# Samples share the prompt's weights in layer 0 and layer 1's in-projection; pages move to layer 1's second half; a sample tail follows

## What was changed

In layer 0, and in layer 1's in-projection, the samples are now columns 512 to 519 of the prompt's pieces, so their 16 weight panels of the two in-projections and 38 of layer 0's out-projection and ConvFFN are not loaded separately. Layer 1's out-projection and ConvFFN go back to 512 columns, and the pages run beside them (the first 8 key groups beside layer 1's in-projection), as does the samples' memory cross-attention of layer 1. After the prompt's output, the samples pass layer 1's out-projection and ConvFFN alone (`tail_samples`), with 38 weight panels streamed through `sring`. Of the diff's 2,400 lines, the core:

```diff
-S_AT = [2, 2] + [3] * 6 + [4] * 9 + [5] + [3] * 5 + [2] + [0] * 8 + [4, 3, 2, 2, 1]
-S_POS = 37
+MIX_POS, IN_POS, LAST_POS = 24, 32, 48
+S_AT = {12: 1, 13: 1, 14: 1, 15: 1, 17: 1, 18: 1, 19: 1, 20: 1, 21: 1, 22: 1, 23: 1, 24: 1, 25: 1, 26: 1, 27: 1, 28: 1}
 KV_STEPS = 9 * 7 + 23
-KV_AT = [1] * 8 + [1, 1, 1, 0] * 3 + [1] * 4 + [1] * 8 + [1, 1, 1, 0] * 4 + [1] * 8 + [1, 1, 1, 0] * 3 + [1] * 8 + [1, 0] * 4 + [1] * 12 + [1] * 4
+KV_AT = {IN_POS + 4: 2, LAST_POS: 2}
+KV_AT.update({IN_POS + i: 1 for i in range(5, 12)})
+KV_AT.update({LAST_POS + i: 1 for i in range(1, 76)})
+M_AT = {LAST_POS + i: 1 for i in range(65, 76)}
+M_STEPS = 11
+S_PANELS = 54
...
+            def tail_samples():
+
+                pe.wait_ge(s_mix, 2)
+                pe.wait_ge(B4.free, B4.n)
                 pe.wait_ge(B6.free, B6.n)
                 for m in range(4):
-                    rows(16 + m, mixS, 8 + m)
+                    rows(16 + m, mixS, m)
                     if m:
-                        sums(7 + m)
...
+                        sums(m - 1)
+                sums(3)
+                column_sums("ms1", (s_sq, 2), sq8)
+                pe.wait_ge(s_h, 1)
                 for u in range(22):
-                    rows(20 + u, hS, 12 + u)
+                    rows(20 + u, hS, 4 + u)
                     if u:
-                        sums(11 + u)
...
+                        sums(3 + u)
+                sums(25)
                 pe.wait_ge(s_act, 1)
                 for m in range(4):
                     for kc in range(3):
-                        rows(42 + 3 * m + kc, actS, 34 + m, 8 * kc, 8 if kc < 2 else 6, kc == 0, kc == 2)
+                        rows(42 + 3 * m + kc, actS, 26 + m, 8 * kc, 8 if kc < 2 else 6, kc == 0, kc == 2)
...
             mem_kv(0)
             in_projection_gla()
+            cursor.pos = MIX_POS
             mem_prompt(0)
-            cursor.pos = S_POS
-            out_projection(0, PROMPT)
-            ffn(0, PROMPT)
+            out_projection(0, FULL)
+            ffn(0, FULL)
+            cursor.pos = -8
             mem_kv(1)
+            cursor.pos = IN_POS
             in_projection()
+            sb_prompt()
+            mem_prompt_sb()
+            cursor.pos = LAST_POS
+            out_projection(1, PROMPT)
+            ffn(1, PROMPT)
+            banks_read(0, 1, 2, 3)
+            for t in range(TT):
+                for q in range(2):
+                    tr_unit(BY[q], ("y", t, q), [(P * a, xT[:, 4 * q + a, P * t:P * t + P]) for a in range(4)])
             for _ in kv_steps:
                 assert False
-            sb_prompt()
-            mem_prompt_sb()
-            out_projection(1, FULL)
-            ffn(1, FULL)
...
+            for _ in memory_steps:
+                assert False
+            tail_samples()
...
             def sample_source(r):
 
-                if r < 16 or r >= 54:
...
+                if r < 16:
+                    return mem_cache("cache_mem_v" if r % 8 >= 4 else "cache_mem_k", r // 8, r % 4)
                 if r < 20:
-                    return wo[0][:, :, PCOL * (r - 16):PCOL * (r - 16) + PCOL]
+                    return wo[1][:, :, PCOL * (r - 16):PCOL * (r - 16) + PCOL]
...
             def k_pages(n):
                 if n < 2:
-                    sp.wait_ge(s_free[n], 18)
+                    panel_read(sp, 4 + n)
                 else:
                     sp.wait_ge(k_used, n - 1)
+                if n == KGROUPS:
+                    sp.wait_ge(r_done, SBH)
                 pages("cache_sb_k", kring, k_in, n)
...
+            for r in range(16, S_PANELS):
+                sample_panel(r)
```

More of the change, by code:

```diff
@@ L371, in shaped, with count_dense, use @@
             return ap if cols == PROMPT else ap.rearrange("p (c n) -> p c n", c=2)
-        def dense_uses(l, stage, i):
[L377 to L390, removed]
+        OUT_COLS = (FULL, PROMPT)
+        def count_dense():
+            uses, n = {}, [0, 0, 0, 0]
+            def use(l, stage, i, b):
+                n[b] += 1
+                uses[l, stage, i] = n[b]
+            for l in range(2):
+                for b in range(4):
+                    use(l, "mem", b, b)
+                for i in range(12):
+                    if i == 4 and l == 0:
+                        for b in range(4):
+                            use(l, "v", b, b)
+                    use(l, "in", i, dense_bank(i, FULL))
+                if l:
+                    for b in range(4):
+                        use(l, "v", b, b)
+                for i in range(KD):
+                    use(l, "out", i, dense_bank(i, OUT_COLS[l]))
+                for i in range(68):
+                    use(l, "ffn", i, dense_bank(i, OUT_COLS[l]))
+            return uses
+        USES = count_dense()
+        def dense_uses(l, stage, i):
+            return USES[l, stage, i]
         def half_src(l, j, h):
@@ L543, in token_panel @@
                                           start=(first and h == 0 and a == 0 and x is src[0]), stop=(last_ and h == 3 and a == 1))
+                    for a, xs_ in ((0, src), (1, src[0:1])) if samples_bank else ():
+                        for x in xs_:
+                            last = mm(PS[0:NB, samples_bank.b, :], x[:, k0 + h, SEQ:TOK], parts[:, n % 2, a, :],
+                                      start=(first and h == 0 and a == 0 and x is src[0]), stop=(last_ and h == 3 and a == 1))
                     done(n, last)
@@ L554, in slot @@
             def slot(r):
-                pe.wait_ge(s_in[r % 4], 16 * (r // 4 + 1))
-                return sring[r % 4]
+                pe.wait_ge(s_in[slot_of(r)], 16 * (use_of(r) + 1))
+                return sring[slot_of(r)]
             def rows(r, src, n, k0=0, nk=None, first=True, last_=True):
                 nk = nk or src.shape[1]
[L562 to L565, removed]
+                if first and n >= 2:
+                    pe.wait_ge(s_rcopy, n - 1)
                 w = tiles8(flat2(slot(r)))
@@ L640, in mem_heads, with mix_samples @@
                         c = NB * h + 4 * half
-                        last = mm(PS[:, 6, c:c + 4], om2[:, half, P * h:P * h + P], selm[:, h, half, :], start=True, stop=True)
-                last.then_inc(B6.full, 1)
-            def samples():
-                column_sums("ms0", (s_sq, 1), sq8)
-                yield
-                pe.wait_ge(s_h, 1)
-                pe.wait_ge(gd_in, 32)
-                B6.put(pe, "s_gd")
-                for k in range(KD):
-                    last = mm(PS[0:GR, 6, 0:NB], wgd[:, k, :], hS[:, k, 0:NB], start=(k == 0), stop=(k == KD - 1))
-                last.then_inc(B6.full, 1)
-                yield
-                rows(0, hS, 0)
-                yield
-                rows(1, hS, 1)
-                sums(0)
-                yield
-                rows(2, hS, 2)
-                sums(1)
+                        last = mm(PS[:, B.b, c:c + 4], om2[:, half, P * h:P * h + P], selm[:, h, half, :], start=True, stop=True)
+                last.then_inc(B.full, 1)
+            def mix_samples():
+                for q in (2, 3):
+                    pe.wait_ge(dense_free[dense_bank(q, FULL)], dense_uses(0, "in", q))
+                tr_unit(B6, ("kS", 0), [(P * j, zT[:, 2 + j, SEQ:TOK]) for j in range(2)])
                 yield
@@ L719, in samples @@
                     for b in range(NB):
[L720 removed]
+                        last = mm(PS[:, 6, NB * h + b:NB * h + b + 1], SS[o:o + 64, b, j, :], qS[o:o + 64, j, b:b + 1], start=True, stop=True)
                 last.then_inc(B6.full, 1)
+                yield
+                column_sums("os", (s_sq, 1), sq_s[:, 0:32])
+                yield
+                for g in range(4):
+                    if g == 0:
+                        pe.wait_ge(mq_ok, 4)
+                    query_rows(0, zS(8, 12), g)
+                    yield
+                score_columns(0)
                 yield
@@ L791, in samples, with memory_samples @@
-                yield
-                rows(64, hS, 45)
-                sums(44, True)
-                yield
-                queries(1, zS[:, 8:12, :], 3)
-                yield
-                sums(45, True)
-                yield
+            def memory_samples():
+                pe.wait_ge(mqs_ok, 1)
+                pe.wait_ge(k_used, 64)
+                for g in range(4):
+                    query_rows(1, mqS, g)
+                    yield
                 score_columns(1)
@@ L866, in after_piece @@
             def after_piece():
-                at(cursor.pos)
+                pos = cursor.pos
+                for _ in range(steps_at(S_AT, pos)):
+                    next(mix_steps)
+                for _ in range(steps_at(KV_AT, pos)):
+                    next(kv_steps)
+                for _ in range(steps_at(M_AT, pos)):
+                    next(memory_steps)
                 cursor.pos += 1
-            def mid_piece():
-                if 0 < cursor.pos < 24:
-                    at(cursor.pos - 1, 1)
```

(184 more changed lines are left out.)

1052 lines of the change are left out of this document (357 added, 695 removed).

## What the kernel has to compute

```python
def layer_tail(x, tok, mq, mk, mv, q_norm, w_o, g_ffn, conv_prev, w_up, conv_w, conv_b, w_down):
    mqn = rmsnorm(mq.reshape(B, L, MEM_HEADS, MEM_HEAD_DIM), q_norm)
    m_out = mem_attend(mqn, mk, mv).reshape(B, L, MEM_WIDTH)
    x = x + jnp.concatenate([tok, m_out], axis=-1) @ w_o            # "out-projection"
    y, conv_new = conv_ffn(rmsnorm(x, g_ffn), conv_prev, w_up, conv_w, conv_b, w_down)
    return x + y, conv_new

x = x_prompt                                     # (1, 512, 1024)
for i in range(DEPTH):                           # DEPTH = 2
    h = rmsnorm(x, norm_mix[i])
    if i % 2 == 0:
        tok, mq, S = gla_mixer(h @ w_in_gla[j], w_gate_up[j], b_gate[j], gla_out_norm[j], None)
    else:
        tok, mq, k, v = sb_mixer(h @ w_in_sb[j], sb_bias[j], None, None)
    mk, mv = mem_kv(mem_prompt, mem_norm[i], w_mem_kv[i], mem_k_norm[i])
    x, c = layer_tail(x, tok, mq, mk, mv, ...)

x = x_sample                                     # (8, 1, 1024)
for i in range(DEPTH):
    h = rmsnorm(x, norm_mix[i])
    if i % 2 == 0:
        tok, mq, S = gla_mixer(h @ w_in_gla[j], ..., state_gla[j])
    else:
        past_k = cache_sb_k[j][page_table].reshape(db, n_pages * 128, SB_HEADS, SB_HEAD_DIM)
        past_v = cache_sb_v[j][page_table].reshape(db, n_pages * 128, SB_HEADS, SB_HEAD_DIM)
        tok, mq, k, v = sb_mixer(h @ w_in_sb[j], sb_bias[j], past_k, past_v)
    x, c = layer_tail(x, tok, mq, cache_mem_k[i], cache_mem_v[i], ..., state_ffn_conv[i], ...)
```

## Baseline

| | before |
|---|---|
| time, median of three runs | 1767.99 us |
| profiled execution, span | 1768.1 us |
| TensorE matmul busy | 1589.8 us (90%) |
| weight load busy | 1227.4 us (69%) |
| VectorE, ScalarE, GpSimd busy | 756.9, 621.2, 543.9 us |
| moved by DMA | 325.96 MB, mean 184 GB/s |
| chain that ended last | PE 73%, DVE 10%, DMA 5%, ACT 5% |

### Profiler output for the unedited kernel

The page is one execution under the profiler, slowest core; times in us unless marked ns, Lnnn a source line. Parts: engine busy times, 40 slices in busy tenths (PEclk is TensorE's granted clock), DMA queues, the critical chain, the costliest instruction groups (busy, mean ns, idle before and its releaser), DMA issues.

```text
span 1768.1 us, 25282 instructions
## 1 busy us (share of the span) xinstructions
PE 1589.8 (90%) x9377; PEld 1227.4 (69%) x9377; DVE 756.9 (43%) x1056; ACT 621.2 (35%) x1057; POOL 543.9 (31%) x464
## 2 busy tenths in 40 slices
PE   6679989986697998999999978999888999999997
PEld 4456656663475765767666656665578999999996
DVE  2460031124376867667776786006433221221221
ACT  2411233223224441444234343236433442342341
POOL 1211222210042332333333334330013444444443
PEclk9887998877798999999999989998999999999999
DMA  8564898643253888998997888641002233332322
GB/s 254 162 219 133 272 354 270 208 156 133 95 190 121 262 280 291 310 328 263 323 339 231 300 276 275 220 161 48 0 25 72 76 92 96 96 96 79 90 84 89
DMA packets 288755, 325.96 MB, mean 184 GB/s; under 512 B 13814, under 2 KB 205952, under 8 KB 288436
## 3 DMA queue, kind: packets, MB, share of 16 engines
q1 hardware_dynamic: 145800, 215.89, 36.6%
q10 hardware_dynamic: 140512, 100.67, 18.7%
q0 software_dynamic: 2320, 7.78, 1.2%
HBM read 315.48 MB, written 8.99 MB: 184 GB/s over the span
## 4 chain that ended last, share of the span: by engine, by line
PE 73%; DVE 10%; DMA 5%; ACT 5%; issue 3%; SPq 2%; POOL 1%; ACTq 0%; DVEq 0%; POOLq 0%
PE PS L526 49%; PE PS L542 4%; PE PS L569 2%; PE PS L485 2%; PE PS L839 2%; DMA wring<-w_ffn_up 2%; PE PS L475 2%; DVE scr L2037 1%; DVE hl_r L2044 1%; DVE prod L2311 1%; SPq L1272 1%; PE PS L587 1%; DVE scr L2316 1%; DMA vring<-cache_sb_v 1%; ACT parts L1469 1%
## 5 line engine op out<-in xcount | busy, mean ns | idle before, releaser
L1396 POOL TENSOR_TENSOR parts<-wring,parts 128x512 fp32r<-128x512 f32 (+1 forms) x400 | 519.0, 1299 | 1168.4 <-ACT parts L1469 1168.2
L526 PE MATMUL PS<-hh_r,parts 128*128 128x260 f32 (+1 forms) x2880 | 721.4, 339 | 20.9 <-DVE hl_r L2044 11.8
L526 PEld LDWEIGHTS PS<-hh_r,parts 128*128 128x128 f32 x2880 | 495.7, 192 | 113.6 <-issue 57.2
L1469 ACT ACTIVATE parts<-wring 128x512 fp32r<-128x512 f32 (+1 forms) x400 | 248.1, 622 | 840.6 <-PE PS L526 697.0
L526 PE MATMUL PS<-hl_r,parts 128*128 128x260 f32 (+1 forms) x1440 | 463.3, 334 | 0.0
L526 PEld LDWEIGHTS PS<-hl_r,parts 128*128 128x128 f32 x1440 | 276.1, 192 | 27.1 <-issue 1.7
L526 PE MATMUL PS<-E_r,parts 128*128 128x260 f32 (+1 forms) x1584 | 265.5, 328 | 4.4 <-issue 2.4
L526 PEld LDWEIGHTS PS<-E_r,parts 128*128 128x128 f32 x1584 | 230.4, 192 | 44.4 <-issue 20.9
L2311 DVE TENSOR_TENSOR prod<-kring,PS 128x1024 f32<-128x1024 f32 x128 | 150.1, 1214 | 30.4 <-DMA kring<-cache_sb_k 30.4
L2316 DVE TENSOR_REDUCE scr<-prod 128x16 f32<-128x1024 f32 x128 | 149.7, 1212 | 0.0
L2527 DVE TENSOR_TENSOR xT<-xT,PS 128x512 f32<-128x512 f32 (+1 forms) x64 | 44.2, 690 | 202.0 <-PE PS L526 202.0
(11 more groups left out here) (305 smaller groups left out, 1465.5 us busy)
## 6 DMA issues: line engine op xcount, KB each, us to landing
vring<-cache_sb_v SPq DMA_DIRECT2D x256, 256.0 KB, 4.1
kring<-cache_sb_k SPq DMA_DIRECT2D x256, 256.0 KB, 4.2
wring<-w_ffn_up ACTq DMA_DIRECT2D x88, 512.0 KB, 5.3
wring<-w_ffn_down ACTq DMA_DIRECT2D x16, 1024.0 KB, 5.6
kring<-w_ffn_up SPq DMA_DIRECT2D x12, 1024.0 KB, 10.2
vring<-w_ffn_up SPq DMA_DIRECT2D x10, 1024.0 KB, 9.3
wring<-w_in_gla ACTq DMA_DIRECT2D x8, 1024.0 KB, 6.6
wring<-w_out ACTq DMA_DIRECT2D x8, 1024.0 KB, 5.3
```

What stands on the lines that cost most here:

```text
L526: last = mm(PS[:, bank + c, 0:w], parts[:, q, a, P * k:P * k + P], x[:, k0 + kk, o:o + w], start=(q == 0 and k == 0 and a == 0 and x is sr ...
L1396: gp.tensor_tensor(part_as(n, 1, src, w), src, part_as(n, 0, src, w), ALU.subtract).then_inc(wlo_ok, 1)
L1469: return fn(dst, src, ACT.Copy)
```

## Expected

It took the kernel before as bound in turn by DMA (sample panels, then pages with TensorE 95% busy) and TensorE alone. Terms -95, -116, -15, +128, +125 summed to +27, 1795 us; predicted 1790, 8 in 10 between 1730 and 1845.

## Measured

The kernel now needs 2.2% more time.

The kernel after the change takes 1807.53 us (median of four runs, 1800.13 to 1816.96), against 1771.83 us before in runs taken beside it: a ratio of 1.0225 (95% interval 1.0178 to 1.0272); the two medians by themselves give 1.020. So it is slower by some 2%, 36 to 40 us. Every ratio here leaves out runs over 1.5% above the fastest of their kernel, which are four of the ten in one experiment. The profiled execution spans 1815.0 us, against 1768.1 before, so the profiles are 47 us apart: the profile after is of the slowest of the four runs, so its stages show some 10 us more than the medians.

The account below looks back on a forecast made before the run.

Parts of the forecast that it names:

- the direction: Whole kernel: slower by over 0.5%, chance 0.58; faster by over 0.5% 0.27, within 0.5% 0.15.
- first stage: Start to layer 0's out-projection: 54 sample panels leave; prompt's pieces, GLA chain and cross-attention remain, 385 us (-95).
- the separate tail: After the prompt's output: 38 panels, 39 MB at 327 GB/s, 119 us, plus short chains, 125 us (+125).
- layer 0's out-projection and ConvFFN: 520 columns without pages should cost what layer 1's did, 450 us instead of 566 (-116).
- Layer 1's half with pages: Layer 1's out-projection and ConvFFN: 173 MB at 298 to 310 GB/s, 578 us (+128).
- In-projection and stick-breaking: Between layer 1's memory keys and out-projection: loses nearly all pages, gains 8 columns, 257 to 242 us (-15).
- the forecast sum (+27): Whole kernel: the stage terms -95, -116, -15, +128 and +125 add to +27, giving 1795 us.

## Review

### Why the prediction had the direction and about half of the size

The forecast was 1790 us, slower by 22; measured were 1807.5 us, slower by 36 to 40 (ratio 1.0225). The range, 1730 to 1845, held it. By the profiles (1768.0 and 1815.0 us), the change gained 122.0 us in the first stage and 6.6 in the in-projection. It paid 111.5 for the separate tail, and 64.1 for the swap in which layer 0's out-projection and ConvFFN lose the pages (-87.8) and layer 1's take them (+151.9). Stage by stage:

- **The main cause is the separate tail.** It streams 39 MB of layer 1's weights when the prompt's work is done, and only the prompt's output is left to overlap with: the last stretch grew from 15.0 to 126.5 us, nearly all that the first stage gave. It is mainly the time of its bytes: with half of them loaded the tail fell to 81.2 us and the whole kernel came back to the time of before (ratio 0.9999, 0.9960 to 1.0039), while half of its matmuls at full bytes left it at 122.8. The forecast added 125 us for it and 111.5 were measured. About 7 of the 13.5 us are the rate: the stream ran at 348 GB/s, not at the 327 read from a mixed stage. The forecast also kept the 15 us of output ahead of the tail, and the stream ran beside them.
- **First stage: right direction, wrong reason.** The forecast took it from 480 to 385 us, with the sample panels holding the DMA at its limit, 327 GB/s; it went to 357.7. The limit was not reached (the tail ran at 348), and in the kernel before, halving the bytes of 50 of the 54 panels brought only 11 us. What went away with the panels is TensorE's work for them: it was busy for 385.7 us before and for 284.6 after, 101 of the 122 us. The largest parts are the panels' row products (61.5 us in the trace of the kernel before, L569) and their sums (25.2 us, L587), of which this stage has none after the change. That this work alone carries the rest was not run; it is read from the two profiles.
- **The step that failed most: layer 0's out-projection and ConvFFN, said to shrink by 116 us** because 520 columns without pages should cost the 450 us of layer 1's. The price was fair (461.6 us; one wait of the chain for an up-projection panel, 14.3 us, covers the 12 more), but the stretch it was taken from was not: 566 us ran to the place where the chain reaches layer 1's memory keys, 17 us behind the last piece of the ConvFFN, and the 450 us had no such end. Those 17 us did not go away; the same stretch takes 36 us after the change (819.3 to 855.5). Between the same ends the gain is 549.4 - 461.6 = 87.8 us. With the next stage, so that the place of the cut does not matter, the forecast gained 131 us and the profiles 94.4.
- **Layer 1's half with pages: 578 us forecast, 601.7 measured**, against 449.8 before. The forecast divided bytes by a rate, 298 to 310 GB/s. The stage moved them at 283, so the size came out near, but partly by luck, because the bytes do not set this stage by themselves. With half of the pages' bytes (109 MB instead of 170) it still took 576 us, where the same division gives some 360. TensorE's own work, which the forecast left out of this price, is 551.6 of the 601.7 us. Half of the page work on VectorE and TensorE brought the stage to 579 us, both halvings to 545: the costs of bytes and of work about add up. Against the half with pages in the kernel before, the stage grew by 52 us. The page steps beside its 76 pieces are 77 of 86, where they were 66, and layer 1's memory attention joined them. In the traces TensorE's products with the values grew from 51.0 to 70.1 us, the memory attention's products are 21 us, and TensorE's idle time grew from 35.5 to 50.1; no run tested these parts one by one. The rows of the value products, before and after (line, engine, operation, shapes, count | busy us, mean ns | idle before):

```profile
L839 PE MATMUL PS<-vring,scr 128*32 128x512 f32 x376 | 51.0, 614 | 10.3 <-DMA vring<-cache_sb_v 10.3
```

```profile
L803 PE MATMUL PS<-vring,paged 128*32 128x512 f32 x512 | 70.1, 620 | 22.9 <-DMA vring<-cache_sb_v 22.6
```

- **In-projection and stick-breaking: 15 us forecast, 6.6 measured** between the ends above.

The terms were off by -27, +28, +8, +24 and -13 us, in the order of the stages: +20 in all, which is the distance between the forecast sum (+27) and the profiles (+47). That the total came as near as this is in part luck: 40 us of errors one way were set against 60 the other way.

The bytes show the same from the other side. After the change the core moves 101 MB in the first 1,087 us (93 GB/s) and 208 MB in the last 728 (286 GB/s); before, panels and pages lay beside the first 1,190 us (238 GB/s), and the last 578 ran at 74. The Trainium skill's page "Perfetto Trace Analysis", section "Optimization Strategy", says that a kernel whose contended engine changes over time may gain when those regimes are interleaved. This change moved the other way, to a longer stretch with little traffic and a denser one behind it, and lost; no run here interleaved them.

### What to carry to other kernels

Loading weights once for two groups of tokens gains little if part of those weights must then be streamed alone at the end: here the first stage gave 122 us, and 39 MB at 348 GB/s, some 112 us that no engine hides, took nearly all of it back. Price a stage that a change fills up by the work it adds to the busiest engine and by the waits that its bytes add, not by bytes over a rate alone, and take both ends of a stretch at the same event before subtracting it from another.

### What the runs showed of the hardware

In the tail TensorE has groups of matmuls between panels that arrive at 348 GB/s. From 1720 to 1760 us the trace has 263 matmuls, and the granted clock is 0.50 of full speed, the lower level, 1.2 GHz. With half the bytes it has 374 in the same 40 us (the tail is further on there, so not all of them are the same matmuls), and the granted clock is 0.96, close to the upper level, 2.4 GHz. The two stretches, after the change and then with half the bytes (stretch, length, busy time by engine, granted clock, DMA share, GB/s):

```profile
1720.00:1760.00 40.00, 37.07 (x263) 20.67 (x258) 2.27 (x13) 4.98 (x13) 0.00 (x0) 0.50 1.10 348
```

```profile
1720.00:1760.00 40.00, 30.64 (x374) 16.83 (x370) 5.73 (x20) 8.46 (x18) 3.99 (x8) 0.96 0.71 226
```

One row product (128 x 32, 256 columns) takes 632 ns in the profile after and 424 with half the bytes, where the granted clock of the whole tail is 0.93, against 0.59. So the busy time of the tail is no measure of its work: 104.2 us busy became 66.6 with nearly the same number of matmuls (781 and 777 in the traces), when only the bytes were halved. And the slower clock is not what made the tail long: with half of the row products the clock stayed at 0.58, TensorE was busy for 75.4 us, and the tail took 122.8. The two lines of that stretch's row products, after and then with half the bytes (line, engine, operation, shapes, count | busy us, mean ns | idle before):

```profile
L597 PE MATMUL PS<-kring,hS 128*32 128x256 f32 x192 | 23.2, 632 | 3.7 <-DMA kring<-w_ffn_up 2.6
```

```profile
L597 PE MATMUL PS<-kring,hS 128*32 128x256 f32 x192 | 14.3, 424 | 1.7 <-DVE hS L2155 1.1 <-DMA kring<-w_ffn_up 0.6
```
